# MoE row gathers with an index bound, and a slot table for each layer

## What was changed

The slots of the table start as 16384 (EMPTY) instead of 0, each layer has a table of its own, both written at the kernel's start, and the row gathers carry an upper bound of 2047 for the index, beyond which a row is not fetched. What a row buffer holds at such a slot then stays, and so the four row buffers are set to 0 at the start of each MoE.

```diff
+EMPTY = 16384
...
-    tab_d = nc.dram_tensor("tab", [8192 + 4096, 1], I32, kind="Internal").ap()
+    tabs_d = [nc.dram_tensor(f"tab{l}", [8192 + 4096, 1], I32, kind="Internal").ap() for l in range(2)]
...
+        row_max = nc.gpsimd.to_reg(NT * 128 - 1)
...
-        Bsc = [Buf(f"sc{i}") for i in range(2 * NT)]
+        Bsc = [[Buf(f"sc{l}_{i}") for i in range(2 * NT)] for l in range(2)]
...
-        slots = sb("slots", [128, 96], I32); Bslots = Buf("slots")
+        slots = sb("slots", [128, 64], I32); Bslots = Buf("slots")
...
-        def route_d(g):
+        def route_d(g, l):
...
-                        out=tab_d, out_offset=bass.IndirectOffsetOnAxis(ap=idx[:, c:c + 1], axis=0),
+                        out=tabs_d[l], out_offset=bass.IndirectOffsetOnAxis(ap=idx[:, c:c + 1], axis=0),
                         in_=tokid[:, t:t + 1], in_offset=None))(),
-                         reads=[Btokid, Bidx[g]], writes=[Bsc[c]], proc="dg")
+                         reads=[Btokid, Bidx[g]], writes=[Bsc[l][c]], proc="dg")
...
-            S.op("dve", lambda e: e.memset(slots[:], 0), writes=[Bslots])
-            dma("sp", "dc", tab_d.rearrange("(p n) o -> p (n o)", p=128), slots[:], reads=[Bslots], writes=Bsc)
+            S.op("dve", lambda e: e.memset(slots[:], EMPTY), writes=[Bslots])
+            for l in range(2):
+                dma("sp", "dc", tabs_d[l][0:8192, :].rearrange("(p n) o -> p (n o)", p=128), slots[:], reads=[Bslots],
+                    writes=Bsc[l])
...
-            dma("sp", "ds", slots[:, 0:64], tab_d[0:8192, :].rearrange("(p n) o -> p (n o)", p=128),
-                reads=Bsc, writes=[Bslots])
+            dma("sp", "ds", slots[:], tabs_d[l][0:8192, :].rearrange("(p n) o -> p (n o)", p=128),
+                reads=Bsc[l], writes=[Bslots])
+            for i in range(4):
+                S.op("dve", (lambda i=i: lambda e: e.memset(hrow[i], 0.0))(), writes=[Bhrow[i]])
...
                         out=hrow[e_ % 4][:, j, :], out_offset=None, in_=xh_d,
-                        in_offset=bass.IndirectOffsetOnAxis(ap=slots[:, 2 * e_ + j:2 * e_ + j + 1], axis=0)))(),
+                        in_offset=bass.IndirectOffsetOnAxis(ap=slots[:, 2 * e_ + j:2 * e_ + j + 1], axis=0),
+                        bounds_check=row_max, oob_is_err=False))(),
                          reads=[Bslots] + Bxh, proc="dg", **w)
```

More of the change, by code:

```diff
@@ L594, in route_step @@
                     for fn in fns:
-                        if fn is route_c:
+                        if fn in (route_c, route_d):
                             fn(gid[u], l)
```

## The computation

```python
def hierarchical_moe(h, w_group_router, b_group_router, w_expert_router, b_expert_router, w_gate_up, w_down):
    t = h.reshape(B * S, D)                                  # D = 1024
    ...                                                      # top-1 group of 4, top-2 of its 8 experts
    combine = (group_onehot[:, :, None] * inner[:, None, :]).astype(h.dtype)  # (T,NG,EPG)
    y = jnp.zeros_like(t)
    for g in range(N_EXPERT_GROUPS):
        gu = jnp.einsum('td,edf->tef', t, w_gate_up[g])       # (T,EPG,2F), F = 256
        gate, up = jnp.split(gu, 2, axis=-1)
        act = jax.nn.silu(gate) * up * combine[:, g, :, None]
        y = y + jnp.einsum('tef,efd->td', act, w_down[g])
    return y.reshape(B, S, D)
...
    for i in range(DEPTH):                                   # DEPTH = 2
        ...
        y = hierarchical_moe(h, ...)
        x = layer_norm(DEEPNORM_ALPHA * x + (1 + gt_f) * y, post_ln_g[i, 1], post_ln_b[i, 1])
```

## The kernel as it stood

| what | value |
|---|---|
| time, median of 3 | 2367.96 us (2362.07 to 2384.44) |
| span of the profiled execution, slowest core | 2335.2 us |
| PE, DVE, ACT, POOL busy | 1310.4, 1252.7, 656.2, 471.3 us |
| DMA moved | 407.91 MB in 91387 packets, mean 175 GB/s |
| q0 (software): share of 16 engines' span | 60.8%, 211.43 MB |
| q1 (hardware): share | 24.9%, 194.34 MB |
| row gathers of the MoE phases (L1347), issues | 128, in two stretches from 629 to about 1100 us and from about 1800 to 2153 us |

### Profiler output for the unedited kernel

How to read it: one execution, slowest core, us unless ns; L and a number is a source line. 1 busy time by engine, 2 the same in 40 slices (tenths; PEclk the granted TensorE clock), 3 DMA queues, 4 the chain that set the end, 5 groups by cost and what they waited for, 6 DMA issues and landing times.

```text
span 2335.2 us, 30598 instructions; the slowest of 8 cores (2300.8 to 2335.2 us)
## 1 busy us (share of the span) xinstructions
PE 1310.4 (56%) x9513; PEld 810.9 (35%) x9655; DVE 1252.7 (54%) x2531; ACT 656.2 (28%) x1255; POOL 471.3 (20%) x578
## 2 busy tenths in 40 slices
PE   1667677774064445453317898888861745555600
PEld 0334344442053333342203444444430634344400
DVE  2465566665153454362318667677654535555367
ACT  1435444442021111111013344444331311112133
POOL 1030011212221111110102221323111311111067
PEclk9778988886577777676658999999985877778755
DMA  9949869599999999899881889888978898999876
GB/s 168 188 102 110 106 82 123 78 113 119 110 167 233 238 231 215 220 206 206 238 157 44 156 163 145 152 151 140 131 103 230 172 252 252 241 262 261 248 250 224
DMA packets 91387, 407.91 MB, mean 175 GB/s; under 512 B 20261, under 2 KB 20261, under 8 KB 79525
## 3 DMA queue, kind: packets, MB, share of 16 engines
q0 software_dynamic: 41584, 211.43, 60.8%
q1 hardware_dynamic: 49626, 194.34, 24.9%
HBM read 449.24 MB, written 160.53 MB: 261 GB/s over the span
## 4 chain that ended last, share of the span: by engine, by line
DMA 37%; PE 23%; DVE 20%; issue 9%; POOL 3%; another core or an unknown queue 3%; ACT 3%; DVEq 1%; SPq 0%; POOLq 0%; ACTq 0%
DMA sb_W<-wb 9%; DMA sb_x<-xd 6%; PE bank L1385 6%; DMA xh<-sb_xnb 3%; PE bank L1077 3%; DMA sb_W<-ys,sb_idx 3%; PE bank L918 2%; PE bank L1732 2%; DMA sb_A<-adaP 2%; DMA sb_hT<-xd 2%; DVE sb_hT L1410 2%; DMA sb_W<-attn_w_qkv 2%; DMA ys<-sb_Z 2%; DMA sb_Z<-gmlp_b_out 2%
## 5 line engine op out<-in xcount | busy, mean ns | idle before, releaser
L1385 PE MATMUL bank<-sb_hT,sb_W 128*128 128x256 bf16 x1984 | 313.2, 326 | 190.9 <-DMA sb_W<-wb 157.4
L1385 PEld LDWEIGHTS bank<-sb_hT,sb_W 128*128 128x128 bf16 x1984 | 225.3, 116 | 248.5 <-issue 193.7
L1367 ACT ACTIVATE sb_hT<-bank,sb_H 128x256 bf16<-128x256 f32 x256 | 130.4, 562 | 428.2 <-PE bank L1358 428.1
L1372 DVE TENSOR_SCALAR sb_hT<-bank,sb_H 128x256 bf16<-128x256 f32 x256 | 126.7, 536 | 201.0 <-PE bank L1358 201.0
L1410 DVE TENSOR_TENSOR sb_hT<-bank,sb_gtbf 128x512 f32<-128x512 f32 x176 | 121.4, 690 | 75.3 <-DMA ys<-sb_hT 59.4
L1732 PE MATMUL bank<-sb_W,sb_Z 128*128 128x512 bf16 x495 | 132.9, 415 | 19.5 <-ACT sb_Z L1725 18.3
L1347 POOL DMA_INDIRECT sb_hT<-xh,sb_slots x64 | 60.9, 951 | 351.7 <-PE bank L1358 303.8
L1658 PE MATMUL bank<-sb_x,sb_Z 128*128 128x512 bf16 x488 | 124.6, 398 | 11.9 <-DVE sb_cact_rep L1713 8.1
L1358 PE MATMUL bank<-sb_ident,sb_hT 128*128 128x128 bf16 x512 | 49.1, 242 | 143.1 <-DMA sb_hT<-xh,sb_slots 73.7
L624 ACT ACTIVATE sb_xnb<-sb_hT,sb_nmr,sb_rstdt 128x1024 bf16<-128x1024 f32 x32 | 39.7, 1240 | 310.5 <-DVE sb_nmr L621 271.4
L611 POOL TENSOR_TENSOR sb_rstdt<-sb_mvt,sb_eps_t 128x1 f32<-128x1 f32 x48 | 14.3, 299 | 556.6 <-DVE sb_R L449 233.7
(11 more groups left out here) (269 smaller groups left out, 2737.9 us busy)
## 6 DMA issues: line engine op xcount, KB each, us to landing
wb<-moe_w POOLq DMA_DIRECT2D x38, 1536.0 KB, 22.2
sb_W<-wb SPq DMA_DIRECT2D x36, 1536.0 KB, 31.7
ys<-sb_hT SPq DMA_DIRECT2D x44, 1024.0 KB, 33.2
sb_W<-moe_w POOLq DMA_DIRECT2D x26, 1536.0 KB, 23.3
ys<-sb_Z SPq DMA_DIRECT2D x20, 1024.0 KB, 31.2
sb_A<-adaP POOLq DMA_DIRECT2D x30, 512.0 KB, 12.0
sb_x<-xin SPq DMA_DIRECT2D x16, 512.0 KB, 10.3
xd<-sb_x SPq DMA_DIRECT2D x16, 512.0 KB, 43.7
```

The source lines that it names most:

```text
L1367: S.op("act", (lambda k=k, src=src: lambda e: e.activation(out=hTe[i][:, k, :], in_=src, func=AF.Identity, scale=H1[haff][:, k:k + 1], bia ...
L1372: S.op("dve", (lambda k=k, src=src: lambda e: e.tensor_scalar(out=hTe[i][:, k, :], in0=src, scalar1=H1[haff][:, k:k + 1], scalar2=H0[haff] ...
L1385: S.op("pe", (lambda k=k, f=f, fc=fc: lambda e: e.matmul(banks[bk][:, f * 256:(f + 1) * 256], wgu[:, k, fc:fc + 128], hTe[i][:, k, :], sta ...
```

## Timing with the edit

Faster: a run takes 6.8% less time than it did.

The changed kernel takes 2198.18 us (median of 4 executions, 2192.22 to 2212.51) against 2367.32 us (median of 4, 2362.07 to 2384.44): a ratio of 0.9318, 95% interval 0.9274 to 0.9362. That is about 169 us less, where 40 were forecast. In some executions the cores of one die show a lower granted clock and take longer: the medians and ranges given here include these, the ratios leave them out.

What follows compares the result with a forecast made beforehand. DMA engines were taken to bound both MoE phases; 60 us of unread rows, 45 kept, less clears, a table store and dearer first issues, gave about 40 us net: 2328 us, range 2282 to 2372 us.

Steps and rivals of the forecast that it cites:

- the DMA engines bound both MoEs: In both MoE phases: DMA engines set the length, busy nine tenths or more of nearly every slice in the first.
- the weights wait because they share these engines with the software queue's traffic: In the MoEs: expert weights wait behind row gathers and casting loads; sb_W<-wb is 30.0% of the first phase's chain.
- half of the gathered rows, 8.4 MB a layer, go: Row gathers of each layer: 4096 of 8192 rows are real; the other 8.4 MB leave the queue.
- a skipped row might still cost a descriptor: Row gathers: some skipped rows may still cost a descriptor, one reason for keeping 45 of 60 us.
- The price of these rows: Unread gathered rows, both layers: 48 to 108 us by the queues' rates, taken as 60 us, 45 us kept.
- the 45 kept: Both MoEs: of 60 us for unread rows, 45 us come back; first and last experts wait for arithmetic and landing.
- the fixed costs are small: Four clears per MoE, 1 us each, partly in the first gather's shadow, and one more 32 KB table store at the start.
- the dearer issue is hidden: GpSimd's gathers: 0.946 us each, 574.9 us idle waiting for TensorE; dearer issue hidden except eight at each phase's start.
- The strongest way to the other side: At the gathers: issue twice as long, skipped rows still occupy the queue, about 10 us a layer lost: 2388 us.

## Looking back

### Why the prediction was wrong

The main cause of the outcome: the unused slots of the unchanged kernel all named row 0 (in the second layer, most of them), and DMA packets that read a row which other packets are asking for at the same time are slow: over all row gathers of the first MoE a packet of two rows took 482 ns in the mean. With nothing changed but the contents of the unused slots, spread over all rows while every row was still fetched, it took 219 ns, and the kernel 2216.58 us, 0.9487 of the kernel before on the same chip (2343.55 us); with the whole change in place but the unused slots back at row 0 a packet took 477 ns and the kernel 1.0079 of the kernel before. The change gained by no longer repeating the row, and by about a quarter of the gain through moving fewer bytes (0.9487 became 0.9318 with the full change).

Point by point:

- That the DMA engines bound both MoEs (the phases of the experts, one in each layer), and that the weights wait because they share these engines with the software queue's traffic: right. The MoEs became 89 and 62 us shorter when 95 and 74 us of packet time left the sixteen engines, and the matmuls' wait for the bf16 weights went from 157.4 to 87.6 us.
- That half of the gathered rows, 8.4 MB a layer, go: right. 407.91 MB became 391.19 MB. The skipped rows stay on the queue as packets of 8 B and 9 ns, 1.1 and 1.2 us over the sixteen engines in the two MoEs; that a skipped row might still cost a descriptor was true and worth nothing.
- The price of these rows: the step that failed. It was taken from the mean rates of the two queues, 24 to 57 us a layer, then put near the cheaper bound at 60 us for both layers, of which 45 were kept. For rows like any others 60 us was close: with the unused slots spread, half of the row packets at 219 and 220 ns make 56 us over 16 engines. But these rows all named one row. If the used packets took the 215 and 220 ns of the changed kernel before too, those with unused rows took (482 x 4096 - 215 x 2040) / 2056 = 747 ns in the first MoE and (404 x 4096 - 220 x 2040) / 2056 = 587 ns in the second, which is 96 and 75 us over 16 engines, 171 us for a term put at 60. The mean over the queue hid this, since its cast weight loads are dear too (1214 ns for their larger packets), so that its rate of 147 GB/s could be laid to the casts alone.
- What the prediction did price, the bytes alone, can be read between the kernel that fetches spread rows and the changed kernel: the first MoE takes 440.0 us there and 424.2 us in the changed kernel, the second 369.3 and 352.5 us, so 33 us together, good to a few us, since the two may have run on different chips. That is less than the 45 kept. The repetition took the rest of the MoEs' gain, 73 and 45 us (513.2 to 440.0 and 414.0 to 369.3).
- That the fixed costs are small: right in sign, a little low in size. A clear took 1.76 us, not the estimated 1 us, and a bounded gather took 0.997 us of GpSimd instead of 0.946. From the issue of the table's load to the first gather of the first MoE it was 8.3 us before (620.75 to 629.02) and 11.6 us in the changed kernel (625.09 to 636.67). The whole change with unused slots at row 0 took 17 us more than the kernel before, between the medians. Between the traces the slowest core's span grew by 27.7 us (2335.2 to 2362.9), of which 16.6 lie in the second MoE (414.0 to 430.6, medians of the cores), where every unused slot now named row 0, and 1.6 in the first. The fixed costs are not separated further; by these numbers they are some 10 us at most, where the prediction took off 5. The rows of the changed kernel, first the clears and who waited for them, then GpSimd's at the gathers:

```profile
L1348 DVE MEMSET sb_hT<- x4: 1765/1765/1765, 634.0 to 1730.9; 128x2048 bf16 x4
...
  POOL sb_hT L1353: 32.7, 2
```

```profile
L1353 POOL DMA_INDIRECT sb_hT<-xh,sb_slots x64: 992/997/1057, 636.7 to 2002.5; - x64
...
  PE bank L1365: 441.2, 55
```

  The 32.7 us put down to the clears are nearly all one wait at the start of the first MoE, which was 31.2 us long in the kernel before too. GpSimd still sits idle 441.2 us waiting for TensorE, so the dearer issue is hidden, as forecast.
- The strongest way to the other side, that skipped rows keep occupying the queue, that each issue doubles and only the costs remain, was wrong: 9 ns a packet, and 0.997 us an issue instead of 0.946.

What the rows could have told: the row gathers had a kind of packet of their own, with a mean of 482 ns in the first MoE but nearly half of them (47%) at 159 ns, while the packets of the same size that store ys and xd on the other queue took 174 ns in the mean. A mean three times the commonest value, on a gather half of whose indices were known to be 0, was the place to look.

The medians fell by 169 us and the spans of the two profiled executions by 143 us (2335.2 to 2192.2). On these two cores the stretches of the traces account for the latter: 90 and 64 us less in the MoEs and 3 us less behind the second, against 8 and 6 us more before the first and between them. The profiled execution of before was about 30 us shorter than its median, and shorter than each of the four timed ones (2362.07 us and more); the other 26 us between the medians are not shown by any trace here.

### What to carry to other kernels

Padding indices of a gather are not free because their data are ignored, nor is their price that of their bytes: if they all name one row, give them different ones (sixteen were enough here), or an index beyond a bound so that nothing is fetched. The first changes only how the table is filled and brought some three quarters of the gain (a ratio of 0.9487 where the full change has 0.9318). When a change removes transfers, price them by the durations of their own packets, and look at the spread of these durations, not by the mean rate of the queue that they share with casts.

### What the runs showed of the hardware

- A 4096 B packet of two gathered rows took 209 to 220 ns in the mean when rows differ (some three quarters of them 159 ns). With all unused slots at one row the mean over all row packets of the first MoE was 482 ns, and by the estimate above about 750 ns for those with unused rows. One row in each gather gave 317 ns over all packets of the first MoE, 16 rows 210 ns, another single row on each core 449 ns. The means of the other packets of 4096 B and more, on either queue, stayed within 7% in all these runs. Why the repeated row is slow was not measured; only that it does not take several cores at one row, and that it goes with how closely together the row is asked for.
- The Trainium skill's page "DMA: Bandwidth & Descriptors", in its section on latency and other measured facts, reports another case in which addresses alone cost bandwidth: copies whose rows lie a large power of two apart, 2 MiB and more, run at down to half rate, and it infers, unverified, that streams meet in the same memory channel. No run here has such a pitch: the unused rows of the spread table are 256 KB apart and took 219 ns a packet, against 210 ns with the neighbouring rows 0 to 15. None tested that cause for the repeated row. What the runs share with it is that the same bytes cost more by their addresses alone: 482 ns and 219 ns for the same packets.
- A gather row beyond the bound leaves a packet of 8 B for each pair, 9 ns, and costs GpSimd nothing but the dearer form: 0.997 us against 0.946 us for the issue of 128 rows.
